# Mixer A in 16 phases of 8 channels with Silu behind the relayout, and mixer B's width-3 convolution on ScalarE and VectorE

## The chip, the cores and the metric

The kernel runs on the eight cores of one Trainium2 chip. Each core takes 2048 of the 16384 tokens, with the 32 tokens ahead of them as a halo, and all the weights; the cores do not talk to each other. The metric is the device time of one execution in microseconds (us), of the slowest core.

## The reference

One layer of a streaming encoder. Everything is per token, except the two causal convolutions:

```
h = LN0(x)*(1+scale1) + shift1                     # scale, shift, gate: silu(c) @ w_ada + b_ada
a_val, a_gate, b_gb, b_gc, b_x, g_a, g_b = split(h @ W_in + b_in)     # 7 parts of 1024 columns
u = causal_depthwise_conv31(a_val * sigmoid(a_gate)) + conv_a_b       # mixer A
u = silu(LN(u; ln_a_g, ln_a_b));  y_a = u @ W_a_out + b_a_out
v = b_gb * causal_depthwise_conv3(b_gc * b_x);  y_b = v @ W_b_out     # mixer B
m = sigmoid(g_a)*y_a + sigmoid(g_b)*y_b
x = LN1(alpha*x + (1+gate1)*(m @ W_o + b_o))
h = LN0(x)*(1+scale2) + shift2
x = LN2(alpha*x + (1+gate2)*(relu(h @ W_up + b_up)^2 @ W_down + b_down))
```

## The kernel before

A core works on two blocks of 1024 tokens, one after the other, in bf16 on TensorE with f32 sums in PSUM. For each block the function `token_mix` goes through four stages, which this text calls by these names:

- **GLU**: 24 steps (8 pieces j of 128 channels by 3 column chunks, list `CH`). A step (`pair`) is two groups of 8 matmuls, a ScalarE activation of the first and a VectorE `scalar_tensor_tensor` of the second into `u`. In block 0 a step also computes the halo columns and masks them.
- **XC**: 24 steps of the same form for mixer B's product `p`. Behind each of the first 16 stands one chunk of mixer A's convolution (`conv_chunk`), then come its layer norm's statistics (`lna_a`, `lna_b`) and the first pieces of its normalization (`norm_step`).
- **GB**: 16 steps (8 pieces by 2 halves of 512 tokens): the gate `b_gb`, times the width-3 convolution of `p`, into `v`; the rest of `norm_step` is dealt out over these steps.
- **merge**: 32 branches of two groups of 8 matmuls (gate, then `v` or `u2` times the output weights). The first two branches read `v`, the third reads all of `u2`, the normalized output of mixer A.

In block 0's merge the next block's tokens are normalized; in block 1's merge the output projection of block 0 runs as side work. Then come `up` and `down`, block by block.

**Mixer A.** Tokens lie in 8 phases (`R`), so that a depthwise convolution of 31 taps is a banded matrix product: an array column is one of 16 channels by 8 phases, with 5 lags (`LAGS`). To get from channels on partitions (`u`) to channel and phase on partitions (`ur`), SP sends 32 DMAs a block, in pieces of 264 bytes. `conv_chunk` is 20 matmuls of 128 columns, and two matmuls of 512 columns against a mask that sum value and square over the channels; VectorE builds the banded matrices from a table (`build_wt`, from `wtab`). Behind the norm ScalarE applies scale, bias and Silu per channel group (64 activations a block into `nb`, L929), and SP sends `nb` back to the channel layout (`u2`) in 32 DMAs, 8 for each quarter `jb`.

**Mixer B.** VectorE builds three diagonal matrices for each piece (`dg3`, L949), and TensorE does the three taps as matmuls, 5 for the first half and 3 for the second.

**Order and queues.** There is no planner around the change: each engine's queue is the order in which the code is written, and an engine that waits holds what stands behind it. PSUM has six rotating banks for matmul groups and two for transposes and sums, so TensorE can be six groups ahead of the engine that reads them. SP issues the relayout, the loads of `x` and the stores; POOL issues the weight loads (casting f32 to bf16), in the order in which weight slots come free, and runs a few tensor operations: in block 1's GB stage it scales `w_o` by the gate, in two operations of 4096 elements (L1244). The gates themselves (`ada_gate`) are four groups of one f32 and eight bf16 matmuls of 512 columns, in the GLU and GB stages of block 0.

Lines 161 (all matmuls but transposes) and 138 and 113 (all DMAs) are helpers; in the rows, tile names tell what is meant.

Of the kernel before, what the change touches and what calls it, by code (L numbers as in the profile page):

```python
# [251 lines left out]
def build_program(needed=None):  # L252
# [211 lines left out]

    arow = [sb(OFF_BC + i * 2048, [1, 512], F32, "arow") for i in range(4)]
    r_arow = [newres("arow%d" % i, OFF_BC + i * 2048, 2048) for i in range(4)]

    def ada_gate(nt, gb, rgb):
        half = nt % 2
        wt, wr = side[nt]  # L470
        i_ = {4: 0, 5: 1, 10: 2, 11: 3}[nt]
        bi = brot.next()
        g = PEGroup(pe, bank_res[bi])
        g.mm(bank_ap[bi], ones_f[0:1, 0:128], arow[i_], [r_arow[i_], r_const])
        for kc in range(KC):
            g.mm(bank_ap[bi], cactb[:, kc, :], wt[:, kc, :], [r_cactb, wr], last=(kc == KC - 1))
        dve.op(lambda e: e.tensor_scalar(gb[:, half * 512:(half + 1) * 512], bank_ap[bi], 1.0, 1.0 / ALPHA, ALU.add, ALU.mult),
               reads=[bank_res[bi]], writes=[rgb])

# [885 lines left out]
```

How the kernel before makes its waits and increments, by code:

```python
    def wait_ev(self, ev, same_ok=False):  # L63
        if ev is None:
            return
        sem, val, key = ev
        if key == self.name and (same_ok or not self.selfsync):
            return
        sid = id(sem)
        if self.seen.get(sid, 0) >= val:
            return
        self.h.wait_ge(sem, self.fw.sem_value(key, val))
        self.seen[sid] = val
# [14 lines left out]
    def mark(self, inst, reads=(), writes=()):  # L88
        self.idx += 1
        if self.fw.needs_inc(self.name, self.idx):
            self.cnt += 1
            inst.then_inc(self.sem, 1)
        ev = (self.sem, self.idx, self.name)
        for r in reads:
            r.r[self.name] = ev
        for w in writes:
            w.w = ev
            w.r = {}
        return ev
# [7 lines left out]
    def dma(self, out, in_, owner, reads=(), writes=()):  # L107
        self.deps(reads, writes)
        if owner.dsem is None:
            self.fw.nsem += 1
            owner.dsem = self.fw.nc.alloc_semaphore("d%d_%s" % (self.fw.nsem, owner.name))
        owner.dcnt += 16
        inst = self.h.dma_start(out=out, in_=in_)
        inst.then_inc(owner.dsem, 16)
        ev = (owner.dsem, owner.dcnt, "dma_" + owner.name)
        for r in reads:
            r.r["dma_%s_%d" % (owner.name, owner.dcnt)] = ev
        for w in writes:
            w.w = ev
            w.r = {}
        return ev
```

## Time and profile before

| | us |
|---|---|
| three timed executions | 1221.96, 1223.59, 1226.87 |
| median | 1223.59 |
| profiled execution, span of its slowest core | 1222.9 |
| spans of the eight cores in it | 1211.4 to 1222.9 |
| TensorE busy in that span | 1122.9 (92%) |
| VectorE, ScalarE, POOL busy | 673.1, 428.5, 178.2 |

The page gives no time for the profiled execution besides its span, so the span is its own time here; the median of the timed runs lies 0.7 us above it. The stages of the slowest core by the trace, in us from the start: prologue to 56.3; block 0: GLU to 122.7, XC to 208.6, GB to 264.4, merge to 376.7; block 1: GLU to 435.1, XC to 514.1, GB to 582.5, merge to 722.5; then up and down of both blocks.

### The profile page before, as it was taken

What the parts mean: (1) busy time and instruction counts of PE and PEld (TensorE: products, weight loads), DVE (VectorE), ACT (ScalarE), POOL (GpSimd) and SP (SyncE); (2) the same over time, 40 slices, a digit from 0 to 9 for tenths busy, and PEclk for the clock granted to TensorE, in tenths of its full rate; (3) what the DMA queues carried; (4) which work ended last, traced back from release to release, by engine and by line L of the source; (5) the groups of instructions that cost most, each with busy time, mean ns of one, the idle gap of its engine ahead of it and who ended that gap; (6) DMA issues with size and microseconds to landing.
All of it is one profiled execution on the core that took longest, in us unless ns stands there. A gap on an engine that the chain in (4) does not pass through costs nothing.

```text
span 1222.9 us, 19036 instructions; the slowest of 8 cores (1211.4 to 1222.9 us)
## 1 busy us (share of the span) xinstructions
PE 1122.9 (92%) x6512; PEld 582.9 (48%) x6512; DVE 673.1 (55%) x1114; ACT 428.5 (35%) x755; POOL 178.2 (15%) x143
## 2 busy tenths in 40 slices
PE   1399999799999999965999999999999989999994
PEld 1266776344445677522444444444444434444441
DVE  6243775746653266567578767777115842220557
ACT  3231335634442234553356653545200033430000
POOL 3000011021100000124212112020060010002300
PEclk9999999899999999987999999999999999999998
DMA  9999776996545653493557575554945299455412
GB/s 214 144 170 160 112 107 87 200 194 104 70 69 90 107 84 50 55 176 51 117 119 142 104 162 98 124 101 90 251 67 94 87 191 205 73 86 82 71 52 86
DMA packets 151782, 141.93 MB, mean 116 GB/s; under 512 B 37860, under 2 KB 140516, under 8 KB 151432
## 3 DMA queue, kind: packets, MB, share of 16 engines
q0 software_dynamic: 104144, 86.65, 50.3%
q1 hardware_dynamic: 47544, 54.07, 15.8%
q8 instruction: 54, 0.88, 0.3%
q14 instruction: 40, 0.33, 0.1%
HBM read 202.04 MB, written 16.78 MB: 179 GB/s over the span
## 4 chain that ended last, share of the span: by engine, by line
PE 74%; DVE 11%; DMA 6%; issue 4%; ACT 2%; SPq 1%; DVEq 0%; POOL 0%; ACTq 0%; another core or an unknown queue 0%; POOLq 0%
PE bank L161 73%; DMA wada<-w_ada 4%; DMA u<-nb 2%; DVE slot L484 2%; DVE cbuf L921 2%; DVE x1r L499 2%; DVE x1r L1120 1%; DVE gt L1118 1%; SPq L138 1%; DMA y<-x1r 1%; PE bank L515 1%; ACT nb L929 1%; DVE fT L1100 1%; DVE x L499 1%; DVE x L501 1%
## 5 line engine op out<-in xcount | busy, mean ns | idle before, releaser
L161 PE MATMUL bank<-hT,wb 128*128 128x512 bf16 (+4 forms) x2304 | 421.7, 337 | 36.8 <-ACT sg L999 15.5
L161 PEld LDWEIGHTS bank<-hT,wb 128*128 128x128 bf16 x2304 | 224.1, 98 | 209.3 <-issue 52.1
L161 PE MATMUL bank<-h2T,wb 128*128 128x512 bf16 x1024 | 226.3, 381 | 5.6 <-ACT rr L1098 2.1
L161 PE MATMUL bank<-wb,fT 128*128 128x512 bf16 x1024 | 221.3, 379 | 1.3 <-ACT rr L1098 1.3
L161 PEld LDWEIGHTS bank<-h2T,wb 128*128 128x128 bf16 x1024 | 99.9, 98 | 126.8 <-issue 9.6
L161 PEld LDWEIGHTS bank<-wb,fT 128*128 128x128 bf16 x1024 | 100.2, 98 | 122.3 <-issue 1.8
L1100 DVE TENSOR_TENSOR fT<-rr 128x512 bf16<-128x512 bf16 x128 | 63.9, 514 | 99.2 <-ACT rr L1098 99.1
L1098 ACT ACTIVATE rr<-bank,pvec 128x512 bf16<-128x512 f32 x128 | 84.2, 683 | 96.0 <-PE bank L161 85.7
L489 ACT ACTIVATE slot<-slot,eps 128x1 f32<-128x1 f32 (+1 forms) x65 | 17.9, 291 | 273.0 <-DVE slot L486 257.0
L138 POOL DMA_DIRECT2D wb<-w_in x38 | 34.0, 902 | 364.5 <-PE bank L161 343.7
L801 ACT ACTIVATE sg<-bank,pvec 128x396 f32<-128x396 f32 (+3 forms) x96 | 51.5, 541 | 85.7 <-PE bank L161 76.0
L1118 DVE TENSOR_TENSOR gt<-bank,g2b 128x512 f32<-128x512 f32 x32 | 21.8, 680 | 107.8 <-PE bank L161 107.8
L929 ACT ACTIVATE nb<-cbuf,pvec 128x128 bf16<-128x128 f32 x128 | 62.7, 491 | 40.0 <-DMA u<-nb 15.5
L1045 ACT ACTIVATE sg<-bank,pvec 128x512 f32<-128x512 f32 x64 | 43.5, 683 | 79.7 <-PE bank L161 78.1
L808 DVE SCALAR_TENSOR_TENSOR u<-bank,pvec,sg 128x396 bf16<-128x396 f32 (+3 forms) x48 | 27.8, 579 | 78.1 <-PE bank L161 70.7
L161 PE MATMUL bank<-v,wb 128*128 128x512 bf16 x256 | 60.4, 379 | 0.0
L161 PE MATMUL bank<-u,wb 128*128 128x512 bf16 x256 | 60.4, 379 | 0.0
L161 PE MATMUL bank<-wo,merged 128*128 128x512 bf16 x256 | 57.9, 379 | 0.0
L808 DVE SCALAR_TENSOR_TENSOR p<-bank,pvec,sg 128x396 bf16<-128x396 f32 (+3 forms) x48 | 27.7, 578 | 45.4 <-PE bank L161 27.4
L484 DVE BATCH_NORM_STATS2 slot<-x 128x6 f32<-128x512 f32 x64 | 44.4, 694 | 6.6
L1058 DVE SCALAR_TENSOR_TENSOR tb<-bank,pvec,sg 128x512 f32<-128x512 f32 x32 | 24.0, 751 | 43.6 <-PE bank L161 26.8
L138 POOL DMA_DIRECT2D wb<-w_up x16 | 14.2, 890 | 229.0 <-PE bank L161 185.5
(102 smaller groups left out, 1101.1 us busy)
## 6 DMA issues: line engine op xcount, KB each, us to landing
wb<-w_in POOLq DMA_DIRECT2D x18, 1024.0 KB, 15.7
wb<-w_up POOLq DMA_DIRECT2D x16, 1024.0 KB, 13.4
wb<-w_down POOLq DMA_DIRECT2D x16, 1024.0 KB, 8.3
wada<-w_ada POOLq DMA_DIRECT2D x12, 1024.0 KB, 22.1
wb<-w_in POOLq DMA_DIRECT2D x20, 512.0 KB, 9.5
xt<-xs SPq DMA_DIRECT2D x16, 512.0 KB, 11.9
x<-xs SPq DMA_DIRECT2D x16, 512.0 KB, 6.2
x1d<-x SPq DMA_DIRECT2D x16, 512.0 KB, 4.2
```

The source lines that it names most:

```text
L138: inst = eng.h.dma_start(out=out, in_=in_)
L161: inst = pe.h.matmul(out, lhsT, rhs, start=self.first, stop=last)
L484: dve.op(lambda e: e.bn_stats(st[:npart, hh, :], src[:npart, hh * 512:(hh + 1) * 512]), reads=[rsrc, res], writes=[res])
L499: dve.op(lambda e: e.scalar_tensor_tensor(dst, dst, sl["mv"][:npart, 0:1], g_b, ALU.subtract, ALU.mult), reads=[rdst, sl["res"], r_bc], wr ...
L801: act.op(lambda e: e.activation(sg[k][:, 0:n], bank_ap[bi][:, 0:n], func, bias=pvec[:, PV_BIN + ca + j:PV_BIN + ca + 1 + j], scale=1.0), r ...
L808: dve.op(lambda e: e.scalar_tensor_tensor(cols(dst, j), view(bank_ap[bi2]), pvec[:, PV_BIN + cb + j:PV_BIN + cb + 1 + j], view(sg[k]), ALU ...
L921: dve.op(lambda e: e.tensor_tensor(v_, v_, src_.unsqueeze(1).broadcast_to([128, 8, NPH]), op_), reads=rr_ + [r_lna], writes=rr_)
L929: act.op(lambda e: e.activation(nb[:, s_, :], cbuf[:, jb, s_, :], AF.Silu, bias=pvec[:, PV_LAB + gi:PV_LAB + gi + 1], scale=pvec[:, PV_LAG ...
L1045: act.op(lambda e: e.activation(sg[k], bank_ap[bi], AF.Sigmoid, bias=pvec[:, bcol:bcol + 1], scale=1.0), reads=[bank_res[bi], r_pvec], wri ...
L1098: act.op(lambda e: e.activation(rr[k], bank_ap[bi], AF.Relu, bias=pvec[:, PV_BUP + fc:PV_BUP + fc + 1], scale=1.0), reads=[bank_res[bi], r ...
L1100: dve.op(lambda e: e.tensor_tensor(fT[:, fc, s * 512:(s + 1) * 512], rr[k], rr[k], ALU.mult), reads=[r_rr[k]], writes=[r_fT[fc][s]])
L1118: dve.op(lambda e: e.tensor_tensor(gt[t % 2], bank_ap[t], g2b[:, hs], ALU.mult), reads=[bank_res[t], r_g2], writes=[r_gt[t % 2]])
```

## The change

- **Mixer A's geometry**: 16 phases of 8 channels, 3 lags. A chunk is 24 matmuls of 64 columns (before: 20 of 128). The relayout takes 64 DMAs a block in each direction, with as many pieces in a DMA as before and each half as long. The table `wtab` has 6144 values a partition (before: 2560).
- **Sums**: for two chunks together four matmuls of 512 columns against a 32-column mask, into four 32-partition strips of one bank; `lna_a` then has a VectorE reduction, two small f32 matmuls (`smat`) and the rest on VectorE.
- **Building**: seven of the 16 banded matrices of a block are built in the GLU stage, one every second step; the 16 chunks stand behind the first 13 steps of XC in block 0, behind the first 8 in block 1.
- **Norm and Silu**: VectorE writes the normalized values into `nb` (three buffers, before two); SP moves them; ScalarE then applies scale, bias and Silu on `u2`, 8 activations of 1024 a block, at GB steps 3 to 12.
- **Mixer B**: per piece one ScalarE activation (tap 2) and four VectorE operations (taps 1 and 0 with their wrapped columns) into an f32 buffer `cv` (two of them); the GB step is then 8 matmuls and one VectorE operation that reads PSUM and `cv`.
- **Block 1** has two column chunks of 512 instead of three, so 16 steps in GLU and XC.
- **Gates**: 64 matmuls of one column for each gate, and a round trip through DRAM that spreads the result over the partitions.
- **Rows of x and y**: a tile of 128 rows is two DMAs of 64 rows; `x1d` is stored in tile order.
- **`w_o`** is scaled in eight pieces of 1024.

```diff
-R = 8
+R = 16
-GC = 16
-LAGS = 5
-CH = [(0, 3), (3, 6), (6, 8)]
+GC = 8
+LAGS = 3
+CHS = [[(0, 3), (3, 6), (6, 8)], [(0, 4), (4, 8)]]
+PRE = 7
...
+        first_build = 8 * NC - 2 * PRE
...
                     glu_side(n_)
+                    if n_ >= first_build and (n_ - first_build) % 2 == 0:
+                        build_wt((n_ - first_build) // 2)
...
+                    k_ = (q_ % 2) * 2 + i_
+                    sgrps[k_].mm(bank_ap[6][32 * k_:32 * k_ + 32, :], smask, t_, [r_cmask, rt_], last=(q_ >= NQ - 2), mark=[rt_])
...
+            for i_ in range(2):
+                g_ = PEGroup(pe, bank_res[7])
+                g_.mm(bank_ap[7][:, i_ * NPH:(i_ + 1) * NPH], smat[:, 128 * i_:128 * (i_ + 1)], red, [r_smat, r_lna], last=True)
...
+            nb, rn = L["nb"][jb % 3], L["r_nb"][jb % 3]
+            dve.op(lambda e: e.tensor_tensor(nb[:, hh * 16:(hh + 1) * 16, :], v_, rstd.unsqueeze(1).broadcast_to([128, 16, NPH]), ALU.mult),
+                   reads=rr_ + [r_lna], writes=[rn[hh]])
...
+        def silu(j):
+            act.op(lambda e: e.activation(L["u2"][:, j, :], L["u2"][:, j, :], AF.Silu,
+                                          bias=pvec[:, PV_LAB + j:PV_LAB + j + 1], scale=pvec[:, PV_LAG + j:PV_LAG + j + 1]),
...
+            act.op(lambda e: e.activation(cv, pj[:, :, HPH:PW], AF.Identity, scale=w_[2]), reads=r_p[j] + [r_pvec], writes=[rc])
+            for k3, o0, o1, r0_, dn in ((1, 1, R, 0, 0), (1, 0, 1, R - 1, 1), (0, 2, R, 0, 0), (0, 0, 2, R - 2, 1)):
+                dve.op(lambda e: e.scalar_tensor_tensor(cv[:, o0:o1, :], pj[:, r0_:r0_ + o1 - o0, HPH - dn:PW - dn], w_[k3], cv[:, o0:o1, :],
+                                                        ALU.mult, ALU.add),
...
+                    dve.op(lambda e: e.scalar_tensor_tensor(v[:, j, s * 512:(s + 1) * 512], bank_ap[bi], pvec[:, bcol:bcol + 1], cvs, ALU.add, ALU.mult),
...
+        silu_at = {3: 0, 4: 1, 5: 2, 6: 3, 8: 4, 9: 5, 11: 6, 12: 7}
...
+    def ada_spread(bi, k_, gb, rgb):
...
+            sp.dma(gd[k_].rearrange("(k p) -> p k", p=128), gt_, own("gd%d" % k_), reads=[rt_], writes=[rd_])
+        sp.dma(gb, gd[k_:k_ + 1, :].broadcast_to([128, D]), own("gb%d" % k_), reads=[rd_], writes=[rgb])
...
-        elif n in (11, 14):
-            scale_wo(n // 14)
+        elif n >= 8:
+            scale_wo((n - 8) // 4, (n - 8) % 4)
```

VectorE's queue in block 0's GLU stage, around its step 10 (`u` is what a step writes, the second row of a step masks the halo, `wt` is a banded matrix). Before:

```order
L808 SCALAR_TENSOR_TENSOR u_563<-bank,pvec_43,sg_566 128x264 [waits s_pe,s_act]
L775 TENSOR_SCALAR u_563<-u_563,pvec_43 128x2x4 [waits s_dve]
L808 SCALAR_TENSOR_TENSOR u_563<-bank,pvec_43,sg_567 128x264 [waits s_pe,s_act]
L775 TENSOR_SCALAR u_563<-u_563,pvec_43 128x2x4 [waits s_dve]
L808 SCALAR_TENSOR_TENSOR u_563<-bank,pvec_43,sg_565 128x396 [waits s_pe,s_act]
```

Now, at the same place:

```order
L815 SCALAR_TENSOR_TENSOR u_558<-bank,pvec_43,sg_561 128x264 [waits s_pe,s_act]
L782 TENSOR_SCALAR u_558<-u_558,pvec_43 128x4x2 [waits s_dve]
L839 TENSOR_TENSOR wt_923<-wtab_44,cmask_46 128x3072 [waits d25_wtab,d4_ada0]
L815 SCALAR_TENSOR_TENSOR u_558<-bank,pvec_43,sg_562 128x264 [waits s_pe,s_act]
L782 TENSOR_SCALAR u_558<-u_558,pvec_43 128x4x2 [waits s_dve]
L815 SCALAR_TENSOR_TENSOR u_558<-bank,pvec_43,sg_560 128x396 [waits s_pe,s_act]
L782 TENSOR_SCALAR u_558<-u_558,pvec_43 128x6x2 [waits s_dve]
L839 TENSOR_TENSOR wt_998<-wtab_44,cmask_46 128x3072 [waits d5_ada1]
```

The wait for the table's landing (`d25_wtab`) has moved from the start of XC, where the first `build_wt` stood, to step 10 of GLU.

ScalarE's queue in block 0's GB stage. Before (`nb` is the Silu ahead of the relayout, `sg` the gate):

```order
L999 ACTIVATE sg_565<-bank,pvec_43 128x512 [waits s_pe]
L929 ACTIVATE nb_2478<-cbuf_1355,pvec_43 128x128 [waits s_act] x4
L929 ACTIVATE nb_2478<-cbuf_1355,pvec_43 128x128 [waits s_dve]
L929 ACTIVATE nb_2478<-cbuf_1355,pvec_43 128x128 [waits s_act] x3
L999 ACTIVATE sg_567<-bank,pvec_43 128x512 [waits s_pe]
L929 ACTIVATE nb_2478<-cbuf_1355,pvec_43 128x128 [waits s_act] x4
L929 ACTIVATE nb_2477<-cbuf_1355,pvec_43 128x128 [waits s_dve,d41_u2_0]
```

Now (`cv` is tap 2 of the width-3 convolution, `u_103` is `u2`):

```order
L950 ACTIVATE u_103_2555<-u_103_2555,pvec_43 128x1024 [waits d41_u2_1]
L950 ACTIVATE u_103_2555<-u_103_2555,pvec_43 128x1024 [waits s_act]
L966 ACTIVATE cv_2669<-p_1459,pvec_43 128x1024 [waits s_dve]
L950 ACTIVATE u_103_2555<-u_103_2555,pvec_43 128x1024 [waits d42_u2_2]
L966 ACTIVATE cv_2668<-p_1459,pvec_43 128x1024 [waits s_dve]
L950 ACTIVATE u_103_2555<-u_103_2555,pvec_43 128x1024 [waits s_act]
L966 ACTIVATE cv_2669<-p_1459,pvec_43 128x1024 [waits s_dve]
L950 ACTIVATE u_103_2555<-u_103_2555,pvec_43 128x1024 [waits d45_u2_3]
```

The wait for a quarter's DMAs (`d42_u2_2` is the third quarter) now stands ahead of the activation that starts a piece of mixer B's convolution; before it stood ahead of a write into a reused `nb`.

SP's queue in block 0, from the first relayout to the last. Before:

```order
L138 DMA ur_564<-u_563 16x16x132 x32
L138 DMA u_93_2476<-nb_2477 128x2x128 x8
L138 DMA u_93_2476<-nb_2478 128x2x128 x8
L113 DMA xt_2979<-xs 128x1024
L113 DMA xt_2982<-xs 128x1024
```

Now:

```order
L144 DMA ur_559<-u_558 8x32x66 x50
L119 DMA gd<-modT_55 128x8x1
L119 DMA g1b_53<-gd 128x1024
L144 DMA ur_559<-u_558 8x32x66 x14
L144 DMA u_103_2555<-nb_2556 128x2x64 x16
L144 DMA u_103_2555<-nb_2557 128x2x64 x16
L144 DMA u_103_2555<-nb_2558 128x2x64 x16
L144 DMA xt_3098<-xs 64x1024 x2
```

The last 14 DMAs into `ur` stand behind a load that waits for a store through DRAM (`gd`), and all four quarters of `u2` (64 DMAs, the fourth again from `nb_2556`) stand ahead of the loads of `x`.

## Rows read from the trace of the kernel before

**Rows 1.** Stages: length, busy us of PE, PEld, DVE, ACT, POOL; clock, DMA, GB/s
```profile
122.70:208.60 85.90, 84.95 (x862) 61.26 (x860) 59.35 (x92) 35.49 (x66) 7.73 (x10) 1.00 0.69 98
208.60:264.40 55.80, 49.07 (x221) 21.25 (x222) 34.37 (x48) 33.96 (x69) 5.82 (x8) 0.94 1.14 194
435.10:514.10 79.00, 78.17 (x720) 56.66 (x721) 51.86 (x66) 34.53 (x65) 3.51 (x5) 1.00 0.43 63
514.10:582.50 68.40, 45.77 (x201) 19.94 (x202) 47.41 (x42) 33.93 (x69) 22.97 (x11) 0.83 0.77 115
```

**Rows 2.** Chain that ended last, in the two GB stages: start, us, what
```profile
219.33 10.45 DMA u<-nb
...
524.75 13.13 DMA u<-nb
...
546.50 16.45 DVE cbuf L921
```

**Rows 3.** Timeline of POOL: start, us, instruction, count
```profile
545.94 15.91 POOL L1244 TENSOR_TENSOR wo<-wo,g1b 128x4096 bf16<-128x4096 bf16 x2
```

**Rows 4.** Timeline of TensorE: gate, chunk, sums, one-column matmuls, cold restart, width-3 taps
```profile
106.38 1.12 PE L161 MATMUL bank<-arow,onesf 1*128 1x512 f32 x2
...
112.05 12.72 PE L161 MATMUL bank<-hT,wb 128*128 128x396 bf16 x96
...
129.20 1.29 PE L161 MATMUL bank<-ur,wt 128*128 128x128 bf16 x20
130.32 1.96 PE L161 MATMUL bank<-hT,wb 128*128 128x264 bf16 x16
...
133.25 0.38 PE L161 MATMUL bank<-cbf,cmask 128*128 128x512 bf16 x1
...
157.33 1.74 PE L161 MATMUL bank<-cact,wada 128*128 128x1 bf16 x64
...
232.83 3.57 PE L161 MATMUL bank<-hT,wb 128*128 128x512 bf16 x8 [6.29 <-ACT sg L999]
...
239.59 0.82 PE L161 MATMUL bank<-p,dg 128*128 128x512 bf16 x5
240.25 1.89 PE L161 MATMUL bank<-hT,wb 128*128 128x512 bf16 x8
```

**Rows 5.** Timeline of VectorE at GLU step 10 of block 0
```profile
86.06 0.49 DVE L808 SCALAR_TENSOR_TENSOR u<-bank,pvec,sg 128x264 bf16<-128x264 f32 x1 [0.97 <-PE bank L161]
```

**Rows 6.** Tile wtab, then tile wada to 130 us: issue, landing
```profile
L113 POOL DMA_DIRECT2D wtab<-wtab x1: 572/572/572, 12.8 to 12.8; - x1
...
DMA to landing us min/median/max: 85.7/85.7/85.7
...
DMA to landing us min/median/max: 11.7/34.1/82.7
```

**Rows 7.** Lines by form: busy us, mean ns, idle before
```profile
L869 DVE TENSOR_TENSOR wt<-wtab,cmask 128x2560 bf16<-128x2560 bf16 x32 | 47.3, 1483 | 0.0
...
L499 DVE SCALAR_TENSOR_TENSOR x<-x,slot,bc 128x1024 f32<-128x1024 f32 x16 | 20.5, 1284 | 1.8 <-DVE slot L493 0.4
...
L921 DVE TENSOR_TENSOR cbuf<-cbuf,mean 128x1024 f32<-128x1024 f32 x16 | 19.5, 1218 | 0.0
...
L808 DVE SCALAR_TENSOR_TENSOR p<-bank,pvec,sg 128x396 bf16<-128x396 f32 x16 | 10.1, 629 | 16.8 <-PE bank L161 14.9 <-ACT sg L801 1.9
...
L775 DVE TENSOR_SCALAR p<-p,pvec 128x12 bf16<-128x12 bf16 x16 | 3.8, 238 | 1.7
```

**Rows 8.** SP's queue: stretches of issues, then tile nb: issue ns, landing us
```profile
68.89 55.53 SPq L138 DMA_DIRECT2D ur<-u  x32
...
213.47 16.52 SPq L138 DMA_DIRECT2D u<-nb  x16
...
L138 SPq DMA_DIRECT2D u<-nb x64: 549/622/1998, 213.5 to 578.3; - x64
...
DMA to landing us min/median/max: 2.1/7.3/13.1
```

More of the change, by code:

```diff
@@ L463, in ada_mod @@
                reads=[bank_res[bi], r_pvec], writes=[rm])
[L465 to L478, printed above, removed]
+    def ada_spread(bi, k_, gb, rgb):
+        gt_ = modT[:, 32 + 8 * k_:40 + 8 * k_]
+        rt_, rd_ = Res("gT%d" % k_), Res("gd%d" % k_)
+        dve.op(lambda e: e.scalar_tensor_tensor(gt_, bank_ap[bi][:, 0:8], 1.0, pvec[:, PV_BADA + 32 + 8 * k_:PV_BADA + 40 + 8 * k_], ALU.add, ALU.add),
+               reads=[bank_res[bi], r_pvec], writes=[rt_])
+        dve.op(lambda e: e.tensor_scalar(gt_, gt_, 1.0 / ALPHA, None, ALU.mult), reads=[rt_], writes=[rt_])
+        with nc.allow_non_contiguous_dma(reason="1024 gate values"):
+            sp.dma(gd[k_].rearrange("(k p) -> p k", p=128), gt_, own("gd%d" % k_), reads=[rt_], writes=[rd_])
+        sp.dma(gb, gd[k_:k_ + 1, :].broadcast_to([128, D]), own("gb%d" % k_), reads=[rd_], writes=[rgb])
     def ln_stats_a(src, npart, sl, rsrc, halves=(0, 1), aggr=True):
@@ L828, in token_mix @@
             wv, rv, iv = ws_get()
-            for c in range(3):
+            for c in range(NC):
                 for jj in range(4):
@@ L953, in token_mix, with norm_step @@
-        build_wt(0)
-        build_wt(1)
+            L["nb"] = [sb(OFF_WT + i * 4096, [128, 32, NPH], BF16, "nb") for i in range(3)]
+            L["r_nb"] = [[newres("nb%d_%d" % (i, h_), OFF_WT + i * 4096 + h_ * 2048, 2048) for h_ in range(2)] for i in range(3)]
+        def norm_step(i):
+            jb, hh, part = i // 4, (i // 2) % 2, i % 2
+            v_ = cbuf[:, jb, hh * 16:(hh + 1) * 16, :]
+            rr_ = [r_cb[jb * 4 + hh * 2], r_cb[jb * 4 + hh * 2 + 1]]
+            if part == 0:
+                dve.op(lambda e: e.tensor_tensor(v_, v_, mean.unsqueeze(1).broadcast_to([128, 16, NPH]), ALU.subtract),
+                       reads=rr_ + [r_lna], writes=rr_)
+                return
+            nb, rn = L["nb"][jb % 3], L["r_nb"][jb % 3]
+            dve.op(lambda e: e.tensor_tensor(nb[:, hh * 16:(hh + 1) * 16, :], v_, rstd.unsqueeze(1).broadcast_to([128, 16, NPH]), ALU.mult),
+                   reads=rr_ + [r_lna], writes=[rn[hh]])
+            if hh == 1:
+                dma_group(sp, [(L["u2"][:, 2 * jb:2 * jb + 2, q * NPH:(q + 1) * NPH], nb[q:128:R]) for q in range(R)],
+                          own("u2_%d" % jb), reads=rn, writes=[L["r_u2"][jb]])
@@ L1186, in glu0_side @@
         elif n == 18:
-            for nt in (4, 5):
-                ada_gate(nt, g1b, r_g1)
+            bi = brot.next()
+            ada_cols((4, 5), bi)
+            ada_spread(bi, 0, g1b, r_g1)
             for nt in (6, 7):
@@ L1206, in gb0_side @@
         if n == 11:
-            for nt in (10, 11):
-                ada_gate(nt, g2b, r_g2)
+            bi = brot.next()
+            ada_cols((10, 11), bi)
+            ada_spread(bi, 1, g2b, r_g2)
     plan = Plan()
     def after_gb0():
-        r_bc2 = newres("bc", OFF_BC, 8192)
-        sp.dma(bc, bc_d[:, 0:2048], own("bc"), writes=[r_bc2, r_bc])
         bst = sb(OFF_TMP + 12288, [128, D], F32, "bstage")
```

363 lines of the change are left out of this document (175 added, 188 removed).

## The prediction

> **What bounds the kernel now.** I read the busy shares by stage first [rows 1]: TensorE has no idle time worth naming in GLU, XC and merge, and the two GB stages are the exception, with 49.1 us busy of 55.8 in block 0 and 45.8 of 68.4 in block 1, the latter at a mean clock of 0.83. The chain of waits names what stands there [rows 2]: in either block 10 to 13 us in which the way of the normalized quarter back to the channel layout (`u<-nb`) is the last thing done, and in block 1 a VectorE multiplication of 16.45 us. The same operation takes 1.22 us by itself [rows 7]; it starts 0.6 us behind POOL's scaling of `w_o`, which runs for 15.91 us [rows 3]. So XC is bound by TensorE, GB by the relayout and that meeting. Merge 0 (112.3 us), merge 1 and the MLP are TensorE's, and the change leaves their matmuls alone. The sum is thus made from GLU's start to merge's start, block by block; what the engines save elsewhere ends nothing.
>
> **What TensorE loses.** Steps by rows 4: a gate half-pair takes 5.67 us (106.38 to 112.05) in each of two places; in its stead stand 64 one-column matmuls, 1.6 to 1.74 us: -4.1 us in GLU and as much in GB. A chunk's 20 matmuls go from 129.20 to 130.32, 1.12 us, 56 ns each, which is 128 columns at 2.4 GHz plus 2.7 ns. The 24 of 64 columns are not in the trace; the bounds are 25 ns (one column) and 56 ns (128 columns). I take 29 ns (64 columns and the same 2.7), near the lower row, since one column shows that the weight load alone fits in 27: 0.71 us a chunk, -6.6 us a block; at the upper end +3.6. The sums take 0.43 us a chunk (two matmuls), 6.9 us a block. Four in strips of one bank are not in the trace: one after the other they cost the same 6.9, side by side a quarter, 1.7. I take 3.4 us. The width-3 taps leave TensorE altogether, 0.66 us each (239.59 to 240.25), 32 of them, 21 us. All of this is worth something only where TensorE ends last.
>
> *A rule against it.* The rows show nothing of strips. The Trainium skill ("TensorEngine Tiling (Array Packing)", Theoretical Speedup) allows four times the rate for stationary operands of at most 32 columns, and under Key Properties says that changing the tiling mode drains the array. By the first alone the result would be 3 us lower in all, by a drain on either side of the 16 groups it comes back to about my value; no run here shows which.
>
> **Block 0, GLU (to 122.7 us before).** `build_wt` now waits for the table at step 10. VectorE gets there at 86.8 us: the step's operation starts at 86.06 [rows 5], the mask follows. The table landed 85.7 us after its issue at 12.8, at 98.5 [rows 6], hidden until now because the first build stood at 123 us. It is queued behind the last `w_ada` tile (issued at 11.6, landed 82.7 later, at 94.3), so its own transfer took 4.2 us; with 2.4 times the values that is 10.2, landing at 104.5. VectorE stands for 17.7 us with all evacuations of `u` behind it. TensorE has free banks for steps 11 to 13 and half of 14, 8.5 us, to 94.5, and goes on at 106.9 (table, 1.78 us of build, one `scalar_tensor_tensor`): 12.4 us idle, and 2.7 for restarting at the 1.2 GHz level, where 8 matmuls that take 1.73 spread over 3.4 us and the next two groups are slow too [rows 4]. +15 us; 0 if the table comes by 87, 20 if it comes at 110. GLU ends at 122.7 - 4.1 + 15 = 133.6.
>
> **Block 0, XC.** Steps 0 to 13 on TensorE: 34.0 us of matmul pairs (2.68 or 1.80 each), 16 chunks 11.4, sums 3.4, gate columns 1.6: 50.4. VectorE has less: 13 steps of 0.9 (0.63 and a mask of 0.24 [rows 7]), 16 additions of about 0.7, nine builds of 1.78 (1.48 scaled by 3072/2560), about 39. New are a round trip in `lna_a` (TensorE waits for a VectorE reduction), 2 us, and the ur relayout: 64 DMAs. Under weight loads 32 took 55.53 us [rows 8], and 14 now stand behind a DRAM round trip. 4 us for the wait of chunk 8, bounds 0 and 15. Step 13 ends at 190.0, step 15 at 194.5.
>
> From there VectorE is the bound. It does, to the end of XC: 9 steps of 0.9; the reciprocal 0.5; 14 of the 16 norm operations at 1.15 (1.22, overlapping a little); two pieces of the width-3 convolution. A piece is four operations of 960, 64, 896 and 128 elements; 1.04 ns an element and 0.22 us fixed from 396 and 1024 elements [rows 7] make 3.0, and 0.09 after each for its dependence: 3.37 us. Together 32.3 us, where TensorE has 20. In GB: 16 operations of 0.70, six pieces 20.2, two norm operations 2.4, small ones 1: 35, where TensorE has 27.6. So VectorE ends at 194.5 + 32.3 + 35 = 261.8, and merge can start 1.7 earlier, with its first gate: **260.1**. The convolution's cover is thus gone; on TensorE it was 10.5 us a block, on VectorE it is 27.
>
> The relayout is the other bound. The first quarter is ready 7.8 us behind step 15, at 202.3; 64 DMAs follow, now in one row, the last landing at 202.3 + 7.3 (median to landing [rows 8]) + 63 s, where s is their spacing; two activations of 1.24 (the size of the 1024-element rows) and merge's third branch can go. It stands 8.6 us behind merge's start, so merge starts at **203.5 + 63 s**. What is s? A DMA has 256 pieces as before, half as long. Issue alone takes 0.62; before, 16 took 16.52, 1.03; the `ur` ones 1.74 under heavier loads [rows 8]. I take 0.95, near the middle row, as the weight loads of GB fill most but not all of the time: 263.4, against 264.4 before. **Block 0: -1.0 us.** The waits for a quarter also sit on ScalarE ahead of the next piece's first operation, so VectorE does not work them off meanwhile.
>
> **Block 1** by the same steps, unshifted. GLU 57.7 (fewer, longer matmuls: -0.7), to 434.4; nothing waits for the table. Steps 0 to 8: 9 pairs of 3.45, chunks 11.4, sums 3.4, round trip 2: 482.3; steps 9 and 10 to 489.2. VectorE then: 6 steps of 0.67, 0.5, 14 norm operations and two pieces, 28.1, and GB 34.5: merge at **550.1**. Relayout: first quarter 9.8 after 489.2, at 499.0, merge at **500.2 + 63 s** = 560.1. Before 582.5: **-22.4 us**. The POOL meeting loses its price: at GB's time no norm operation is left, and eight pieces of 2 us replace 15.9.
>
> *A rule against that.* What rows 2 and 3 show is a VectorE operation with two SBUF tensors held until POOL's operation ended. The Trainium skill ("GPSIMD Engine Reference", Specifications) says that POOL's SBUF interfaces are shared with VectorE and contended by instructions with two SBUF inputs; the trace agrees for `tensor_tensor`, and has no such meeting of a `scalar_tensor_tensor`. By that rule the convolution's operations would wait up to 16 us, merge starts at 566, and the result is 6 us above mine.
>
> **The rest.** Split loads and stores cost issues of 0.4 us on SP, beside work; only the last store, two DMAs for one, ends the kernel: +1. Sum: -1.0 - 22.4 + 1 = -22.4 on the profiled span of 1222.9, 1200.5; the median of the runs is 0.7 above that span: **1201 us**.
>
> **Rivals.**
> 1. *The relayout keeps up, VectorE alone is the bound* (s at most 0.8). For it: the issue of 0.62, and that an idle TensorE releases no weight slots, which thins the traffic. Against: the middle row. 260.1 and 550.1: -4.3 - 32.4 + 1, 1188; without the table's wait 1173.
> 2. *The relayout is what ends the stages*: 128 DMAs in place of 64 at s of 1.13 or more, where 126 s + 203.5 + 500.2 - 264.4 - 582.5 + 1 passes zero. For it: 1.74 in block 0's GLU. At 1.25 it is +15, **1239**, slower. Against: GB's weight pieces are half as large as those of GLU.
> 3. *TensorE gets no cheaper*: 64 columns cost the 56 ns of 128 and the strips go one after the other. 0.63 x 32 + 6.9 = 27 us, on the part of XC where TensorE is the bound: 1228. The one-column row speaks against it.
>
> **Chances.** Mine (s from 0.8 to 1.1) 0.45, rival 1 0.33, rival 2 0.15, rival 3 0.07. 0.5% (6 us) is about what a measurement of this kernel tells from no change. Mine and rival 1 are faster but for s near 1.1 (0.03); rival 2 from 1.1 to 1.18 is no change (0.06), beyond slower (0.09); rival 3 is split. That makes 0.75 faster, 0.12 the same, 0.13 slower. The range goes from rival 1 without the table's wait to a little short of 1239, 1174 to 1234; mine alone is 1185 to 1218.
>
> **What would show it.** In the profile after: VectorE's first `wt` ending an idle time of over 10 us in block 0's GLU and TensorE idle 10 us or more near 95 us; chunks at 0.7 us; VectorE over 90% busy from step 15 of XC on; ScalarE's `u2` activations waiting for `u<-nb` and 64 issues a block spaced 0.8 to 1.1. I am wrong if the table lands before 90, if `u<-nb` is nowhere a releaser, or if merge, up or down change in length by more than 5 us.

## The result, and the profile after

The changed kernel takes 1279.3 us (1279.0 to 1279.9) where the kernel before takes 1225.2 beside it (1222.0 to 1226.9): a ratio of 1.0447, interval 1.0429 to 1.0464. It is slower by 54 us where 22 us less were forecast, and outside the range. The times below are those of undisturbed executions (in some, one die runs at a lower clock).

Stages of the changed kernel on its slowest core (core 3; length, busy us of PE, PEld, DVE, ACT, POOL; clock, DMA, GB/s): GLU, XC and GB of block 0, GB of block 1.

```profile
57.00:131.90 74.90, 66.75 (x464) 42.07 (x464) 35.06 (x69) 18.68 (x32) 5.26 (x6) 0.95 1.06 147
131.90:263.50 131.60, 89.75 (x964) 59.89 (x964) 66.26 (x101) 33.67 (x59) 9.63 (x11) 0.83 0.69 89
263.50:319.90 56.40, 28.75 (x162) 11.80 (x162) 32.36 (x46) 19.74 (x17) 2.63 (x3) 0.82 0.77 102
...
568.50:637.30 68.80, 29.45 (x97) 10.76 (x97) 45.36 (x43) 19.63 (x17) 26.29 (x13) 0.77 0.81 123
```

Against [rows 1] and the stages ahead of the prediction: block 0's GLU is 8.5 us longer (74.9 against 66.4), its XC 45.7 (131.6 against 85.9), its GB 0.6; block 1 has its old length (206.8 against 205.8 from GLU to merge), though TensorE has 16 us less to do in its GB; merge, up and down differ by less than 2. With 0.7 in the prologue that is the 55 us of the span. So the loss is block 0's XC, and the forecast gain did not come in the two GB stages, which keep their old lengths (56.4 against 55.8 and 68.8 against 68.4). What TensorE waited for (idle time and releaser in brackets):

```profile
103.19 14.21 PE L167 MATMUL bank<-hT,wb 128*128 128x396 bf16 x72 [7.81 <-DVE u L815]
...
149.82 2.72 PE L167 MATMUL bank<-ur,wt 128*128 128x64 bf16 x48 [18.26 <-DMA ur<-u]
...
195.79 1.44 PE L167 MATMUL bank<-ur,wt 128*128 128x64 bf16 x24 [20.47 <-DMA ur<-u]
...
277.43 5.53 PE L167 MATMUL bank<-hT,wb 128*128 128x512 bf16 x16 [13.90 <-DVE v L1022]
...
584.02 5.83 PE L167 MATMUL bank<-hT,wb 128*128 128x512 bf16 x16 [15.48 <-DVE v L1022]
```

The first is the table: VectorE stands 13.0 us ahead of its first `wt` operation for it, and it landed 88.2 us after its issue at 12.5 (85.7 before, [rows 6]).

```profile
  DMA wtab<-wtab: 13.0, 1
```

The second and third are chunks 0 and 8 of mixer A, waiting for `ur`. SP's queue (start, us, DMAs) tells why; in [rows 8] the same relayout was 32 DMAs in 55.53 us and 16 in 16.52:

```profile
70.00 91.14 SPq L144 DMA_DIRECT2D ur<-u  x50
161.24 0.54 SPq L119 DMA_DIRECT2D gd<-modT  x1
173.09 0.33 SPq L119 DMA_DIRECT2D g1b<-gd  x1
173.51 22.46 SPq L144 DMA_DIRECT2D ur<-u  x14
241.01 72.33 SPq L144 DMA_DIRECT2D u<-nb  x64
...
551.58 54.71 SPq L144 DMA_DIRECT2D u<-nb  x48
```

50 DMAs take 91 us, then SP stands 11.9 us for the gate's store to DRAM, and the last 14 take 22.5, 10.0 of them in one issue behind the broadcast load `g1b`. The fourth and fifth wait are VectorE, held by the norm operation that writes the fourth quarter into the first quarter's buffer, whose 16 DMAs are under way:

```profile
275.21 1.23 DVE L943 TENSOR_TENSOR nb<-cbuf,lna 128x1024 bf16<-128x1024 f32 x1 [12.40 <-DMA u<-nb]
...
581.99 1.22 DVE L943 TENSOR_TENSOR nb<-cbuf,lna 128x1024 bf16<-128x1024 f32 x1 [14.40 <-DMA u<-nb]
...
587.02 3.32 DVE L968 SCALAR_TENSOR_TENSOR cv<-p,pvec,cv 128x960 f32<-128x960 bf16 x4 [1.35 <-ACT cv L966]
...
594.14 9.98 DVE L968 SCALAR_TENSOR_TENSOR cv<-p,pvec,cv 128x960 f32<-128x960 bf16 x4 [1.35 <-ACT cv L966]
...
591.29 20.25 POOL L1252 TENSOR_TENSOR wo<-wo,g1b 128x1024 bf16<-128x1024 bf16 x8
```

The two `cv` rows are one piece of the width-3 convolution alone and one beside POOL's scaling of `w_o`, which is the last row. What TensorE was to save it did save: a chunk takes 0.72 us (156.35 to 157.07), and the four matmuls against the 32-column mask run side by side, four of 512 columns in the time that [rows 4] show for one (0.39 and 0.38 us):

```profile
162.26 0.88 PE L167 MATMUL bank<-ur,wt 128*128 128x64 bf16 x24
163.07 0.39 PE L167 MATMUL bank<-cbf,cmask 128*32 128x512 bf16 x1
...
163.08 0.39 PE L167 MATMUL bank<-csq,cmask 128*32 128x512 bf16 x1
163.40 2.85 PE L167 MATMUL bank<-hT,wb 128*128 128x396 bf16 x16
```

### The profile page after: what moved, and what is told of

Same layout as the page of the kernel before. It is cut to its first block, busy times and chain, and to the rows that moved or that the text cites. A ratio compares the mean times of both kernels' runs of the same rounds, so it can differ in the third digit from the quotient of the medians.

```text
span 1277.9 us, 18452 instructions; the slowest of 8 cores (1262.1 to 1277.9 us)
## 1 busy us (share of the span) xinstructions
PE 1088.7 (85%) x6352; PEld 535.8 (42%) x6352; DVE 704.4 (55%) x1132; ACT 389.1 (30%) x621; POOL 181.0 (14%) x149
## 4 chain that ended last, share of the span: by engine, by line
PE 58%; DVE 13%; SPq 12%; DMA 9%; issue 5%; ACT 2%; DVEq 0%; POOL 0%; ACTq 0%; POOLq 0%
PE bank L167 57%; SPq L144 12%; DMA wada<-w_ada 4%; DVE cv L968 3%; DMA u<-nb 3%; DVE slot L479 2%; DMA wb<-w_up 1%; DVE v L1022 1%; DMA gd<-modT 1%; ACT cv L966 1%; DVE x1r L494 1%; DVE fT L1108 1%; PE bank L510 1%; DVE cbuf L939 1%; DVE x L653 1%
## 5 line engine op out<-in xcount | busy, mean ns | idle before, releaser
L167 PE MATMUL bank<-hT,wb 128*128 128x512 bf16 (+2 forms) x2048 | 430.0, 368 | 73.7 <-DVE v L1022 59.9
L167 PEld LDWEIGHTS bank<-hT,wb 128*128 128x128 bf16 x2048 | 203.3, 101 | 276.0 <-issue 106.8
L808 ACT ACTIVATE sg<-bank,pvec 128x396 f32<-128x396 f32 (+2 forms) x80 | 47.9, 602 | 126.8 <-PE bank L167 98.3
L968 DVE SCALAR_TENSOR_TENSOR cv<-p,pvec,cv 128x960 f32<-128x960 bf16 (+1 forms) x64 | 61.5, 961 | 23.4 <-ACT cv L966 18.4
L167 PE MATMUL bank<-ur,wt 128*128 128x64 bf16 x768 | 29.3, 197 | 40.8 <-DMA ur<-u 38.7
L839 DVE TENSOR_TENSOR wt<-wtab,cmask 128x3072 bf16<-128x3072 bf16 x32 | 56.0, 1750 | 13.0 <-DMA wtab<-wtab 13.0
L815 DVE SCALAR_TENSOR_TENSOR u<-bank,pvec,sg 128x396 bf16<-128x396 f32 (+2 forms) x40 | 26.0, 650 | 55.2 <-PE bank L167 49.0
L815 DVE SCALAR_TENSOR_TENSOR p<-bank,pvec,sg 128x396 bf16<-128x396 f32 (+2 forms) x40 | 26.0, 649 | 44.2 <-PE bank L167 29.5
```

The costliest lines, as they stand in the source:

```text
L167: inst = pe.h.matmul(out, lhsT, rhs, start=self.first, stop=last)
L808: act.op(lambda e: e.activation(sg[k][:, 0:n], bank_ap[bi][:, 0:n], func, bias=pvec[:, PV_BIN + ca + j:PV_BIN + ca + 1 + j], scale=1.0), r ...
L815: dve.op(lambda e: e.scalar_tensor_tensor(cols(dst, j), view(bank_ap[bi2]), pvec[:, PV_BIN + cb + j:PV_BIN + cb + 1 + j], view(sg[k]), ALU ...
L839: dve.op(lambda e: e.tensor_tensor(t.rearrange("p a m (c q) -> p (a m) c q", q=R), tab, msk, ALU.mult), reads=[r_wtab, r_cmask], writes=[rt])
L968: dve.op(lambda e: e.scalar_tensor_tensor(cv[:, o0:o1, :], pj[:, r0_:r0_ + o1 - o0, HPH - dn:PW - dn], w_[k3], cv[:, o0:o1, :], ALU.mult, ...
```

## The experiments

**What costs how much in the changed kernel.** Single edits to it (1279 us); each time is that of one execution. The gate's round trip first:

```diff
-            ada_spread(bi, 0, g1b, r_g1)                 # GLU step 18
+            side["out"] = ada_spread(bi, 0, g1b, r_g1)   # its two DMAs: at XC step 0
```

> The changed kernel (1279 us) with the store and the load of the first gate through DRAM issued behind the last DMA into `ur`, not ahead of the last 14 of block 0. Theory A (the round trip holds SP: 11.8 us of waiting for `gd` and 10 us in one issue behind the broadcast load): TensorE's 20.5 us wait at chunk 8 falls below 5, and the time by 14 to 20, to 1259 to 1265. Rival (SP's queue is late by itself, the round trip only fills a gap): chunk 8 still waits over 10 us, 1270 to 1279.

1266.0. On the core shown above the 20.5 us at chunk 8 are gone and the 16.1 at chunk 0 stay. Theory A holds, with a time 1 us above its range: it moved 13, the span of that core 18 (another core is then the slowest).

```diff
-            L["nb"] = [sb(OFF_WT + i * 4096, ...) for i in range(3)]
+            nbo = [OFF_WT + i * 4096 for i in range(3)] + [OFF_CB if b == 0 else OFF_TAB + 8192]
...
-            nb, rn = L["nb"][jb % 3], L["r_nb"][jb % 3]
+            nb, rn = L["nb"][jb], L["r_nb"][jb]
```

> The changed kernel with a fourth buffer for the normalized quarters, so that VectorE's last norm operations do not write into the buffer whose 16 DMAs are under way. Theory A (VectorE stands 12.4 us in block 0 and 14.4 us in block 1 behind that landing, with the convolution behind it): both waits go, GB is bound by the relayout's last landing, block 0's merge starts 5 to 9 us earlier and block 1's 12 to 18: 1252 to 1262. Rival (ScalarE's `u2` activations, which wait for the same landing ahead of the next piece's convolution, take the place): under 8 us in all, 1271 or more.

1263.1, 1 us above the range: VectorE waits for `u<-nb` nowhere, and on core 3 the two merges begin 8 and 18 us earlier (the second with the first's 8 in it), as theory A had it. (So that the fourth buffer is free, this edit also changes the order in which block 1's rows of `x` take their buffers.)

```diff
-(ur[GC * r:GC * (r + 1), jb], u[:, 2 * jb:2 * jb + 2, r * PW:(r + 1) * PW])
+(ur[GC * r:GC * (r + 1), jb, :, 0:1], u[:, 2 * jb:2 * jb + 1, r * PW:(r + 1) * PW])          # half the pieces, block 0
+(ur[GC * r:GC * (r + 1), jb, :, :, 0:PW // 2], u[:, 2 * jb:2 * jb + 2, r * PW:r * PW + PW // 2])  # half as long, block 0
```

> The changed kernel; in block 0 each of the 64 DMAs into `ur` moves the first of its two channel pieces only (128 pieces of 132 bytes in place of 256), and mixer A's matmuls read that half twice, so block 0's mixer A is not the reference's. As many DMAs, half the pieces. Theory A (beside weight loads a DMA costs SP the time in which every engine of the 16 moves its 16 pieces, each with a weight piece between): issues of 2 to 4 us beside loads fall to 1 to 2, TensorE's wait for chunk 0 (18.3 us) falls below 5, the time by 20 to 38, to 1241 to 1259. Theory B (the cost is by DMA, in issue): no change, 1274 to 1284.

1259.0. Chunk 0 no longer waits; the gate's wait at chunk 8 is left:

```profile
150.41 0.87 PE L167 MATMUL bank<-ur,wt 128*128 128x64 bf16 x24 [0.95 <-DVE wt L839]
175.11 1.44 PE L167 MATMUL bank<-ur,wt 128*128 128x64 bf16 x24 [21.16 <-DMA ur<-u]
```

> The changed kernel; in block 0 each of the 64 DMAs into `ur` moves its 256 pieces at half their length (66 bytes), and the matmuls read the first half of a phase twice, so block 0's mixer A is not the reference's. As many DMAs and pieces, half the bytes. Theory A (by piece): no change, waits of 18 and 20 us for chunks 0 and 8, 1275 to 1282. Theory C (by byte): as with half the pieces, 1241 to 1259.

1276.2, with 9 us at chunk 0 and 27 at chunk 8 on core 3 (18 and 20 expected, 36 in all against 38). Half the bytes take 3 us off, half the pieces 20: the cost is by piece.

```diff
-                                          own("u2_%d" % jb), reads=rn, writes=[L["r_u2"][jb]])
+                                          own("u2_%d" % jb), reads=rn, writes=[L["r_u2"][jb]], alt=act)   # every second DMA; ur likewise
```

> The changed kernel with every second DMA of the relayout, in both directions, issued by ScalarE instead of SP, so that the same 128 DMAs a pass lie in two queues. Theory A (each engine gives the queues turns, a small piece for a weight piece): two small pieces pass for one weight piece, so beside loads the spacing falls from about 2.1 to 1.2 us; the 64 DMAs into `u2` take 45 to 55 us in place of 72, chunk 0's wait falls by 10 or more, the time by 20 to 40, to 1239 to 1259. Rival (the turns are not by queue; ScalarE is only held by issuing): the spacing of all DMAs together stays, the time is 1272 to 1300.

1335.7, slower by 56: the time fits neither, but the mechanism shows. Between 75 and 84 us, beside weights (q0), either queue moves as many pieces (q1 SP, q10 ScalarE) as SP's alone did in the same stretch of the changed kernel (the first two rows; the count is the first number):

```profile
q0 software_dynamic: 1351, 1.36, 105.4%
q1 hardware_dynamic: 650, 0.08, 12.0%
...
q0 software_dynamic: 1370, 1.38, 100.9%
q1 hardware_dynamic: 627, 0.08, 11.6%
q10 hardware_dynamic: 645, 0.08, 6.5%
```

So the turns are by queue. But ScalarE stands while it issues beside loads (three DMAs in 9.46 us at 90.4), its `sg` activations are late, and TensorE, which reuses their banks, waits for them:

```profile
162.99 6.90 PE L169 MATMUL bank<-hT,wb 128*128 128x264 bf16 x32 [20.09 <-ACT sg L810]
```

```diff
-        elif n >= 8:
-            scale_wo((n - 8) // 4, (n - 8) % 4)
```

> The changed kernel without POOL's eight scalings of `w_o` in block 1's GB stage (so the output misses the gate there; nothing else is left out). Theory A (POOL's operations hold VectorE's convolution, which shows groups of 9.98, 6.54 and 6.85 us there and 3.31 elsewhere): all groups 3.3 us; VectorE gives back 10 us for the two that lie beside the scaling, the merge stage starts 3 to 10 us earlier (the relayout's last landing is then late next), 1269 to 1276. Rival (the groups are long for another reason, the DMA traffic): they stay, 1277 to 1281.

1265.4, and all six pieces of block 1's GB take the same:

```profile
586.85 3.32 DVE L968 SCALAR_TENSOR_TENSOR cv<-p,pvec,cv 128x960 f32<-128x960 bf16 x4 [1.35 <-ACT cv L966]
593.96 3.32 DVE L968 SCALAR_TENSOR_TENSOR cv<-p,pvec,cv 128x960 f32<-128x960 bf16 x4 [1.35 <-ACT cv L966]
```

Of the three long ones in the changed kernel, two lie beside the scaling (9.98 and 6.54, 9.9 us over 3.31 each). The third lies beside POOL's next work, two additions of `bob` to `x`:

```profile
627.95 6.85 DVE L968 SCALAR_TENSOR_TENSOR cv<-p,pvec,cv 128x960 f32<-128x960 bf16 x4 [1.34 <-ACT cv L966]
...
629.39 2.15 POOL L642 TENSOR_TENSOR x<-x,bob 128x1024 f32<-128x1024 f32 x1 [4.24 <-DMA x<-xs]
```

Without the scaling the last piece is over (621.8) before these additions start (631.7). All three cost 13.4, and the time fell by 13.9: theory A's mechanism, below its range (1269 to 1276), since the third long one counted too.

**How they add.**

> The two edits of the first runs together (gate behind the last `ur` DMA, fourth buffer). Each alone gave 13 and 16 us. If they lie in different stretches, as theory A has it, they add: 1247 to 1253. If the second only hides what the first gives (the relayout into `u2` starts earlier and meets more loads), under 20 together, 1259 or more.

1250.1: 13 and 16 add.

```diff
+    pool.dma(wtab.rearrange("p a b -> p (a b)"), wtab_d, own("wtab"), writes=[r_wtab])
     for nt in (4, 5):
         ada_load(nt, OFF_H[1] + (nt % 2) * 8192, "h%d" % (nt % 2))
```

> Gate late, fourth buffer, relayout in two queues, and the load of `wtab` ahead of the first two gate tiles of `w_ada`. Theory A: no wait of TensorE for the table (13 us less of VectorE's idle, landing before 87), none over 5 us for `ur`, GB bound by VectorE: about 45 us a block, 1195 to 1225. If two queues do not help: 1245 to 1265.

1321.3, outside both ranges: VectorE no longer waits for the table, but TensorE waits for ScalarE's `sg` again (13.8 us at 92.6), so the two queues undo the rest, for the reason given above.

**What sets the rate of a piece.** In the kernel before, with 264-byte pieces, the relayout passed one piece for one weight piece; in the changed kernel one for two. Packets, MB and engine share of SP's queue (q1) and of the weights (q0), first of before from 98 to 106 us, then of the changed kernel from 122 to 145:

```profile
q0 software_dynamic: 1162, 1.17, 89.3%
q1 hardware_dynamic: 1226, 0.30, 29.4%
```

```profile
q0 software_dynamic: 3596, 3.63, 105.0%
q1 hardware_dynamic: 1748, 0.22, 12.7%
```

My first theory was the length, so two pieces were joined:

```diff
-        u = sb(OFF_U, [128, KC, TW], BF16, "u")
+        u = sb(OFF_U, [128, 4, R, 2, PW], BF16, "u")
-(ur[GC * r:GC * (r + 1), jb], u[:, 2 * jb:2 * jb + 2, r * PW:(r + 1) * PW])
+(ur[GC * r:GC * (r + 1), jb].rearrange("c g j n -> c g (j n)"), u[:, jb, r].rearrange("p j n -> p (j n)"))   # u2 likewise
```

> The changed kernel with the two channel pieces of a pair side by side in `u` and in `u2` for each phase, so that one of the 64 DMAs moves 128 pieces of 264 (or 256) bytes instead of 256 of 132 (or 128): the same bytes and DMAs, half the pieces, each twice as long; nothing is left out. Beside weight loads the changed kernel's trace shows 75 relayout pieces for 155 weight pieces a us, that of before 141 for 147, with pieces twice as long. Theory A2 (the short piece passes only once for two weight pieces, a long one for each): 1 to 1 again, no wait over 3 us for chunk 0, the 64 DMAs into `u2` in 45 to 55 us in place of 72, the time 1230 to 1245. Rival (the turns are the same for any length; only the number counts): 1 to 2 stays, as with half the pieces in block 0 (1259) and some us from `u2`, 1248 to 1259.

1248.9, the rival's range, and the rival's ratio (130 to 150 us): length is not it, and that theory fell.

```profile
q0 software_dynamic: 2350, 2.37, 98.1%
q1 hardware_dynamic: 1175, 0.29, 11.5%
```

> Joined pieces, the gate behind the last `ur` DMA, and the fourth buffer. If the three waits are separate, 13 and about 8 us below the joined pieces alone: 1208 to 1226. If the relayout was all there was to it (the gate's round trip and the buffer hidden once pieces are joined): within 5 us of joined pieces alone.

1233.9, 15 less, between the two expectations: separate waits, less than their sum, since joined pieces already shorten VectorE's two (from 26.8 us to 11.0 in all).

> As the run before, with `wtab` loaded ahead of the first two gate tiles of `w_ada`. Theory A (with the `ur` queue no longer late, VectorE's 13 us wait for the table in block 0's GLU is on the path): the wait goes, 8 to 13 us less than the run before. Rival (the table's pieces of 12 KB only delay something else that then ends last, the gate tiles or the weights): within 3 us of it.

1228.7, 5 less, between the two. VectorE no longer stands for the table (0.7 us), but `ur` is still late beside the loads:

```profile
135.57 2.72 PE L167 MATMUL bank<-ur,wt 128*128 128x64 bf16 x48 [14.50 <-DMA ur<-u]
```

```diff
-            act.op(lambda e: e.activation(cv, pj[:, :, HPH:PW], AF.Identity, scale=w_[2]), ...)
+            dve.op(lambda e: e.tensor_tensor(V["dg"][j % 2], ident..., pvec[...], ALU.mult), ...)   # taps as matmuls, as before
```

> As the run before, with mixer B's width-3 convolution back on TensorE (diagonal matrices, eight matmuls a piece) and ScalarE adding the gate's bias. Theory A (behind joined pieces VectorE with its 27 us of convolution a block ends the GB stages): 5 to 20 us less than the run before, all in the two GB stages. Rival (the relayout's last landing ends them): within 4 us of it; second rival (TensorE, 21 us a block dearer, ends XC's tail and GB): 4 to 15 us more.

1228.6, no difference, as the first rival has it: where the convolution is done is worth nothing there. (The taps are 21 us of TensorE in both blocks together, 0.65 us for each of 32 halves, and not 21 a block as the second rival has it.)

What the kernels that pass one for two have in common is 8 partitions on the narrow side of a DMA (a phase of `ur`, or of `nb`, is 8 channels); before it was 16.

```diff
-(ur[GC * r:GC * (r + 1), jb], u[...])
+(ur[16 * (r // 2):16 * (r // 2) + 16, jb, 8 * (r % 2):8 * (r % 2) + 8], u[...])
-nb[q:128:R])
+nb[q // 2:128:8, 16 * (q % 2):16 * (q % 2) + 16])
```

> The changed kernel with each relayout DMA's narrow side spread over 16 partitions of 16 pieces, in place of 8 of 32: same DMAs, pieces, lengths and bytes, but the pieces land in (or come from) the wrong phase, so mixer A is not the reference's. Theory A3 (a DMA with 8 partitions on one side is moved by 8 of the 16 engines, which have to give every second turn to the weights, while the other 8 move weights alone): 1 to 1 beside weight loads, about 140 pieces a us, chunk 0's wait under 3 us, the DMAs into `u2` in 45 to 58 us instead of 72, the gate's wait at chunk 8 still 10 to 22: 1238 to 1254. Rival (the ratio is set by queue and load alone): 75 to 155 stays, 1272 to 1284.

1243.9. One for one again (125 to 140 us), chunk 0's wait gone, the gate's left (24.7 us, 10 to 22 expected), and the 64 DMAs into `u2` in 63.0 us (72 in the changed kernel, 45 to 58 expected):

```profile
q0 software_dynamic: 2274, 2.30, 95.5%
q1 hardware_dynamic: 2263, 0.28, 25.1%
```

With DMAs, pieces, lengths and bytes the same, only the partitions are left (and with them how many pieces lie in each). The Trainium skill ("DMA: Bandwidth & Descriptors", Why a DMA increments its semaphore by 16 and not by 1) says that a DMA issued from SP runs on the largest number of engines up to 16 that divides the slowest dimension of both sides, and on the lowest-numbered ones: 8 here, and the same 8 each time. The rows agree in every ratio; they do not name the engines, so that these are always the same 8 no run here shows.

> Joined pieces, gate late, four buffers and early table (1228.7 us) with the narrow side over 16 partitions, wrong phases as in the run before. Theory A3: 128 pieces at 140 a us cost 0.9 us beside loads, so the relayout is bound by SP's issue of 0.67; chunk 0 waits under 3 us (14 before) and the 64 DMAs into `u2` take 45 to 52 us; 1205 to 1217, bounded by VectorE's convolution in GB. Rival (VectorE already bound the GB stages): only chunk 0's wait goes, 1212 to 1222.

1209.0 with `u2` in 46.4 us: 70 us less than the changed kernel and 1.3% less than the kernel before beside it (1224.6). Chunk 0 no longer waits; chunk 8 still does, 10.0 us on the slowest core. How much of the 16 us under the kernel before is due to the new geometry is not shown: the scaling in eight operations, which this kernel has, takes 12 us off the kernel before by itself (next run). A layout of 16 phases of 8 channels with 16 partitions in each DMA and the phases right was not tried.

**What the lessons give the kernel before.** `w_o` in eight operations as in the changed kernel, then the gates as one-column matmuls with the late round trip:

```diff
-        elif n in (11, 14):
-            scale_wo(n // 14)
+        elif n >= 8:
+            scale_wo((n - 8) // 4, (n - 8) % 4)
```

> The kernel before (1223.6 us) with only the scaling of `w_o` in eight operations in place of two. Theory (VectorE's 16.45 us hold behind POOL's 15.9 us ends block 1's GB): the hold falls to 2 us a meeting, 8 to 14 us less, 1210 to 1216. Rival (the relayout's landing, 13 us earlier in that stage, is late next): under 4 us less, 1219 to 1224.

0.9902 of the kernel before (0.9867 to 0.9938), 12 us: theory. In place of 16.45 us [rows 2] the norm operations, 1.2 us alone, now wait a little each:

```profile
548.46 2.68 DVE L921 TENSOR_TENSOR cbuf<-cbuf,rstd 128x1024 f32<-128x1024 f32 x1
553.48 3.15 DVE L921 TENSOR_TENSOR cbuf<-cbuf,mean 128x1024 f32<-128x1024 f32 x1
```

> The same with the gates as 64 one-column matmuls and the round trip through DRAM behind the last DMA into `ur` (and, for the second gate, behind the relayout). Theory (TensorE ends GLU: two half-pairs of 5.67 us give way to 1.74): 3 to 5 us less than the run before in block 0's GLU, 0 to 4 in its GB, 1203 to 1212. Rival (the `ur` relayout ends GLU as it does in the changed kernel): within 2 us of it.

0.9914 (0.9888 to 0.9941): no gain beside it, which is the rival's size. The first chunk starts 3 to 7 us earlier, core by core, as theory has it, but the cores come apart (1188.7 to 1209.9 us, before 1201.9 to 1213.9), and the slowest is hardly earlier.

```diff
+            if jb == 2 and len(L["nb"]) == 2:
+                o_ = OFF_CB if b == 0 else OFF_TAB
+                L["nb"] += [sb(o_, [128, 16, NPH], BF16, "nb"), L["nb"][0]]
-            nb, rn = L["nb"][jb % 2], L["r_nb"][jb % 2][hh]
+            nb, rn = L["nb"][jb], L["r_nb"][jb][hh]
```

> The kernel before with `w_o` scaled in eight operations and a third buffer (in block 0 at the start of `cbuf`, in block 1 in the table's place) for the third quarter of the normalized output, so that ScalarE does not wait for the first quarter's DMAs. Theory (that wait, 10 us of the chain in block 0 and 14 in block 1, holds ScalarE's gate activations and through them TensorE): TensorE's idle times of 5 to 9 us in either GB stage go and the 1.2 GHz stretch behind each with them, 10 to 20 us less than the scaling alone, 1192 to 1203. Rival (VectorE and the relayout's last landing are late next): under 6 us less, 1206 to 1213.

0.9795 (0.9778 to 0.9812), 1197.9 us: theory. In block 0's GB stage TensorE has no idle time over 0.4 us left (6.29 before [rows 4]). In block 1's the long wait for ScalarE is gone too; what is left are waits for VectorE of 2.3 us at most, with slow groups behind them. Block 1's longest, first with the scaling alone, then here:

```profile
542.89 3.57 PE L161 MATMUL bank<-hT,wb 128*128 128x512 bf16 x8 [9.58 <-ACT sg L999]
```

```profile
537.14 3.32 PE L161 MATMUL bank<-hT,wb 128*128 128x512 bf16 x8 [2.33 <-DVE sg L1006]
```

This beats both kernels.

> The same with the gates as one-column matmuls and the late round trip through DRAM. In the profile without the third buffer it took 5 us from GLU on most cores, but the time did not move, since a core waited 2.7 us at the merge's first `u2` and others ran long in XC. Theory (with the third buffer nothing hides the 5 us): 3 to 6 us less than the run before, 1187 to 1199. Rival: within 2 us of it.

0.984 (0.981 to 0.987), 1204.6: neither. Merge 0 begins 3 to 9 us earlier than without the gates, but the cores come apart (1188 to 1204), and TensorE waits in merge 0 for `u2`: 8.7, 5.4, 6.2 and 5.7 us on cores 1, 2, 5 and 7 (1195 to 1204 us), not at all on cores 4 and 6 (1188). So the relayout's last landing takes the gain back where it is late; why it is late on some cores is open.

## Why the prediction was wrong, step by step

**Right.** The table's wait: VectorE 13.0 us (17.7 forecast), TensorE 7.8 (12.4), GLU's end at 131.9 (133.6). A chunk 0.72 us (0.71), the strips 0.33 for two chunks (0.43 taken). A piece of the convolution 3.32 alone (3.37). Block 1 to XC's end 138.0 us from its start (140.6 by the working). Merge, up and down the same within 2 us. Not right, but near: the issues into `u2` stood 1.13 and 1.08 us apart (0.95 taken, 0.8 to 1.1 allowed).

**Failed: "4 us for the wait of chunk 8, bounds 0 and 15".** It was 38.7 us in two waits: 18.3 at chunk 0, for which the sum had no term, and 20.5 at chunk 8. Even by its own row, 64 DMAs at 1.74 us are 111 us from 70.0 on, to 181, far behind the end of GLU; that sum was not made. And I took the 1.74 us spacing of [rows 8] as a property of loads and the new DMAs as no dearer, "256 pieces as before, half as long". Beside loads a DMA of 256 pieces took 256 / 153 = 1.7 us before (1226 pieces in 8 us) and 256 / 76 = 3.4 after (1748 in 23), and there are twice as many. Half-length pieces buy nothing (the short-piece run), and 8 partitions halve the rate (the sixteen-partition run). Of the second wait, the gate's round trip is 12 us of SP, whose place in the queue was named beforehand, and 10 more in one issue behind the broadcast load, which were not foreseen.

**Failed: VectorE's bound and the relayout's bound as two numbers of which the later one counts.** 14 norm operations were to lie in XC. The fourteenth writes into the buffer that the first quarter's DMAs read, so VectorE stands 12.4 and 14.4 us with the convolution behind it, and the two bounds add up in part. By the prediction's relation merge starts 1.2 + 63 s behind the first quarter, 72.4 and 69.2 us at the measured spacings; it was 78.9 (241.0 to 319.9) and 85.7 (551.6 to 637.3). VectorE, forecast over 90% busy from step 15 of XC on, was busy 57% and 66% of the GB stages. The order of SP's queue shown ahead of the prediction had the reuse (`nb_2556` twice); the working did not follow who waits for it. Of rival 2, whose side it came out on, the spacing was right for block 0 and the mechanism only half.

**Failed: "The POOL meeting loses its price".** The norm operations did escape it; the convolution met it. The convolution's operations read two SBUF tensors; beside POOL the two long ones of a piece take 2.6 to 3.0 us instead of 1.2, the two short ones 2.0 to 2.2 instead of 0.3. On core 3 that is 9.9 us beside the scaling and 3.5 beside the additions of `bob`, and 13.9 us of time in the run without the scaling. The rule of the Trainium skill quoted in the prediction ("GPSIMD Engine Reference", Specifications) was the better forecast; the trace now agrees for `scalar_tensor_tensor`.

**Sums that do not come out.** VectorE's terms from step 15 to the end of XC add up to 31.4 us, not 32.3, and in block 1 to 27.4, not 28.1; its bounds move by 0.9 and 0.7, and the forecast, which goes by the relayout's, does not. The spacings 0.8 to 1.1 give 1188 to 1220 us, not 1185 to 1218.

**What the runs leave.** Gate order 13, buffer 16, partitions 35, scaling 14, each alone; they overlap. All but the scaling, with joined pieces and the early table, give 70. Not settled: why the relayout lands later on some cores of the gate versions, and what the new geometry is worth with 16 partitions in each DMA and the right phases.

## What to carry to other kernels

Before a tile geometry is changed, count for each DMA the partitions on its narrower side and the pieces, and price it beside the loads that run at the time; bytes say nothing for pieces of 66 to 264 bytes. Follow each reuse of a buffer to the engine that will stand for it, and add what is queued behind: two bounds may be compared only if no queue goes through both. An engine's operations on two SBUF tensors want to lie where POOL does none, or POOL's work wants to be cut small.
